# One piece's low part, cut between the two choices of experts or behind the slot numbers

**Trace summary.** One profiled execution on the slowest core, in us unless ns is written; L12 is line 12 of the kernel. 1 busy time (PEld: TensorE's weight loads), 2 busy tenths in 40 slices (PEclk: granted clock), 3 DMA queues, 4 the chain that ended last, 5 costly groups with the idle time before them and its releaser, 6 DMA issues.

```text
span 2853.8 us, 33891 instructions
## 1 busy us (share of the span) xinstructions
PE 2738.2 (96%) x13658; PEld 2184.8 (77%) x13658; DVE 1739.1 (61%) x2518; ACT 1294.9 (45%) x1946; POOL 427.0 (15%) x248
## 2 busy tenths in 40 slices
PE   7999899999999999999999999999999699999998
PEld 3577566777888888887788877787888588887777
DVE  5777555477444454446344426633343799999998
ACT  3531868242221111226354346524442477777775
POOL 1000450004000000014000000000000257333333
PEclk9999999999999999999999999999999899999999
DMA  8311200021111111104001130210022899999996
GB/s 319 118 60 60 100 31 1 30 74 59 46 58 45 45 60 45 45 30 147 17 1 46 58 118 16 89 45 15 1 69 95 309 358 383 386 384 383 375 375 253
DMA packets 121701, 367.40 MB, mean 129 GB/s; under 512 B 14698, under 2 KB 48776, under 8 KB 96960
## 3 DMA queue, kind: packets, MB, share of 16 engines
q1 hardware_dynamic: 105280, 335.44, 31.9%
q0 software_dynamic: 16256, 29.71, 2.9%
HBM read 360.88 MB, written 29.38 MB: 137 GB/s over the span
## 4 chain that ended last, share of the span: by engine, by line
PE 69%; DMA 11%; DVE 11%; ACT 6%; issue 2%; POOL 0%; SPq 0%; POOLq 0%; DVEq 0%; ACTq 0%
PE PS L181 64%; PE PS L192 4%; DMA MR<-in_w_e_up 4%; DMA MR<-in_w_e_gate 3%; DMA MR<-in_w_e_down 3%; DVE ML L3486 3%; ACT MH L3481 1%; PE PS L643 1%; DVE ST L509 1%; DVE BIG L503 0%; ACT BIG L1104 0%; DVE XR L1862 0%; DMA BIG<-in_w_ada 0%; DVE CWL L3014 0%; ACT FWH L1730 0%
## 5 line engine op out<-in xcount | busy, mean ns | idle before, releaser
L3486 DVE TENSOR_TENSOR ML<-MR,MH 128x2048 fp32r<-128x2048 f32 x144 | 329.5, 2300 | 29.0 <-ACT MH L3481 28.9
L181 PE MATMUL PS<-MH,MX 128*128 128x512 f32 x1024 | 322.8, 397 | 12.7 <-DVE ML L3486 10.5
L3481 ACT CAST MH<-MR 128x2048 fp32r<-128x2048 f32 x144 | 275.3, 1913 | 92.7 <-DMA MR<-in_w_e_up 44.6
L181 PE MATMUL PS<-BIG 128*64 128x128 f32 (+12 forms) x1616 | 244.5, 350 | 16.5 <-DVE BIG L3806 5.2
L181 PEld LDWEIGHTS PS<-MH,MX 128*128 128x128 f32 x1024 | 190.0, 190 | 58.3 <-DVE ML L3486 18.5
L181 PE MATMUL PS<-FWH,FHH 128*128 128x512 f32 x528 | 206.9, 392 | 6.5 <-DVE XR L1879 2.2
L181 PE MATMUL PS<-FXL,FWH 128*128 128x512 f32 x544 | 212.0, 390 | 0.0
L181 PE MATMUL PS<-FWH,FHL 128*128 128x512 f32 x528 | 206.1, 390 | 0.0
L181 PEld LDWEIGHTS PS<-BIG 128*64 128x64 f32 (+5 forms) x1616 | 145.0, 165 | 78.2 <-issue 51.4
L181 PE MATMUL PS<-FXH,FWH 128*128 128x512 f32 x512 | 199.8, 390 | 1.1 <-DVE FWL L1734 1.1
L181 PE MATMUL PS<-ML,MX 128*128 128x512 f32 x512 | 200.6, 392 | 0.0
(11 more groups left out here) (586 smaller groups left out, 6071.2 us busy)
## 6 DMA issues: line engine op xcount, KB each, us to landing
MR<-in_w_e_gate SPq DMA_DIRECT2D x50, 1024.0 KB, 18.0
MR<-in_w_e_up SPq DMA_DIRECT2D x48, 1024.0 KB, 21.2
MR<-in_w_e_down SPq DMA_DIRECT2D x46, 1024.0 KB, 19.4
FWR<-in_w_ff SPq DMA_DIRECT2D x32, 1024.0 KB
XR<-in_w_e_down SPq DMA_DIRECT2D x18, 1024.0 KB, 19.6
BC<-in_w_ada SPq DMA_DIRECT2D x32, 512.0 KB, 3.6
XR<-in_w_e_up SPq DMA_DIRECT2D x16, 1024.0 KB, 21.2
XR<-in_w_e_gate SPq DMA_DIRECT2D x14, 1024.0 KB, 19.4
```

The lines of the kernel that those rows point to most:

```text
L181: ins = pe.matmul(o, l, r, start=(start and n == 0), stop=(stop and n == len(pairs) - 1), skip_group_check=True)
L3481: act.copy(cut_at(MH, i), raw(i)).then_inc(e.w_hi.up(), 1)
L3486: dve.tensor_tensor(cut_at(ML, i), raw(i), cut_at(MH, i).bitcast(F32), ALU.subtract).then_inc(e.w_lo.up(), 1)
```

**Old kernel.**

| | us |
|---|---|
| median of 3 runs | 2853.93 |
| lowest and highest of the 3 | 2849.56, 2858.56 |
| the profiled execution, its own time | 2855.6 |
| its span on the core | 2853.8 |
| PE busy (share of the span) | 2738.2 (96%) |
| DVE busy | 1739.1 (61%) |
| ACT busy | 1294.9 (45%) |
| data moved, mean | 367.40 MB, 129 GB/s |

**Computes.**

```python
g_sel = jnp.argmax(p_group, axis=-1)
...
top_p, top_i = lax.top_k(jax.nn.softmax(e_logits, axis=-1), TOP_K)
...
x_pad = jnp.zeros((n_rows, d), xf.dtype).at[dest].set(xf[token_of])
...
hid = jax.nn.silu(xb @ w_gate[e]) * (xb @ w_up[e])
return hid @ w_down[e]
```

**Change tried.** The low part of piece 0 is made between the two calls of `dve_choose` instead of behind `IDX`. The wait on the `xz` rows goes with it, and a wait on the router's last transposes is added. Nothing else is different; no other engine's list changes.

```diff
@@ -3813,6 +3813,9 @@
             dve_choose(0, 6, 6)
+            V.wait_ge(*xz_out[8])
+            V.wait_ge(*rt_tr[16])
+            dve_wcut(main, 0)
             dve_choose(6, 8, 8)
...
@@ -3960,8 +3963,6 @@
         def dve_first():
             dve_route()
-            V.wait_ge(*xz_out[8])
-            dve_wcut(main, 0)
             dve_wcut(main, 1)
             dve_gates()
```

**Effect.** Change in run time: +0.27%.

The changed kernel takes 2860.14 us (median of 12 runs, 2856.21 to 2867.03), the kernel before 2852.5 us (12 runs, 2849.15 to 2858.56). The ratio is 1.0027, with a 95% interval from 1.0020 to 1.0035: 7.7 us more, between 5.7 and 10.0. The profiled execution took 2858.8 us, 2857.0 of it in the span.

The account below looks back on a forecast made before the run. Bound: the dependent chain from DVE's second choice through list and gather to PE's first product. 2.20 + 4.6 - 0.7 = +6.1 us, on the median's scale 2853.93 + 6.1 = 2860.0 us (+0.21%); range 2854 to 2867.

Parts of the forecast that it names:

- The bound and the chain: Second choice, list, gather 0, first product: each microsecond DVE spends between the choices moves all by one; experts only shift.
- Term 1: DVE between the two choices: one more 2048-wide subtraction ahead of the second choice, +2.20 us on the chain, certain.
- Term 2: DVE ahead of the moved subtraction: stands from 2228.95 until the xz rows land at 2233.55, +4.6 us.
- The two other waits: Ahead of the moved subtraction: piece 0's high part and the router's last transposes are ready before DVE comes, cost 0.
- Term 3: SP's fetches: piece 8 goes out 6.2 us earlier, piece 9 some 4.6 us later; effect on the time taken at 0.
- the stream decides: Fetches of the later experts set the end, so the delay vanishes in slack: -0.7 to -2.5 us, 2851.4 to 2853.2; chance 0.05.
- Term 4: POOL's gather of expert 0's rows: only piece 9 beside it, so 6.7 us instead of 7.41, -0.7 us.
- The rule quoted there: At gather 0: DMA engines alternate between queues packet by packet, so SP's backlog holds the gather up little; gather gain 0.
- Term 5: PE's first products of expert 0: clock already at the low level, so longer idling changes nothing, taken at 0.
- A wait without cost: Between the choices: xz rows have landed by 2228.95, leaving +1.5 us, 2855.4; chance 0.12.
- Slower by more: Gather 0 goes as gather 1 did and the slow clock covers a second dozen products: +11.0 us, 2864.9; chance 0.13.
- the bound of 0.3%: Whole time: 8.6 us, about what a measurement can tell from no change; the forecast lies 2.5 us inside it.

Follow-up runs that it names:

- e1: Changed kernel with SP writing the last residual and xz rows behind pieces 0 and 1 instead of 0 to 3; +3.4 us on before (0.9 to 6.0).
- e2: Kernel before with the two waits (xz rows, last transposes) between the choices, both subtractions left behind the list; +7.4 us on before (4.6 to 10.3).
- e3: Changed kernel with the low part of piece 1 moved between the choices too; +5.7 us on before (3.1 to 8.3).
- e7: Changed kernel with the gates ahead of the one subtraction left behind the list; +2.3 us on before (-0.3 to 4.9).
- e10: Kernel before with the gates ahead of the two subtractions and each subtraction split in quarters; -0.6 us on before (-3.1 to 2.0).
- e8: Kernel before with each of the two subtractions behind the list split into four instructions of 512; -6.0 us on before (-8.8 to -3.4).
- e9: Kernel before with each of the two subtractions behind the list split into two instructions of 1024; -2.9 us on before (-5.4 to -0.3).
- e6: Kernel before with the nine gate instructions ahead of the two subtractions behind the list, a repeat run; -4.6 us on before (-7.1 to -2.0).

**Why the prediction was right, and where it was not.**

**The bound and the chain.** Right. The list came 6.59 us late and the first product 6.54, and the experts shifted: 600.5 to 602.4 us from first product to end in all twelve traces.

**Term 1, the subtraction.** 2.20 forecast, 2.21 read after, 2.29 in e1.

**Term 2, the wait.** 4.6 forecast from a write that the trace of before did not time; 4.33 read, 4.44 in e2, 5.55 in e3. The two other waits cost nothing, as e1 shows. The value came from the landing of the write ahead on the queue and from packet sizes, which were the nearest rows; a median residual write would have said zero. That the value was met to 0.3 us is in part luck: from issue to landing the `xz` write took 11.41 to 12.70 us in the four traces that wait for it.

**Term 3, the fetches.** Right in direction and in result. Piece 8 was 6.4 us earlier and piece 9 4.4 later against the first choice (6.2 and 4.6 forecast), and neither reached the end of the program. The rival "the stream decides" fell with the result: the product came 6.54 us late and nothing behind it caught that up. What the term left out is that a fetch can get ahead of gather 0, which is the next term.

**Term 4, the gather: this step failed.** The prediction read 5.4 against 8.9 us as a half empty against a full DMA, held that with piece 8 through the gather had less beside it, and took 0.7 us off. Measured: 7.36 against 7.41, nothing. It kept the gather's instruction at 2.29 us, rightly (2.30). What it missed is that one fetch is enough: in both kernels the end of the subtraction sets off a fetch 1.35 us behind the gather's start, piece 8 before and piece 9 after, and its packets move ahead of the gather's. The runs put the rest on DVE's instruction, which lets that happen: 4.3 to 4.8 us to the transposes without a long subtraction at its start, 7.4 to 7.7 with one.

The rule quoted there (the Trainium skill, DMA: Bandwidth & Descriptors, Queues, rings and completion order) gave the better value for this term, 0, but not for the reason drawn from it, that SP's backlog should hold the gather up little. In the changed kernel 103 packets of 8 KB passed while the gather stood, six or seven for each of the 16 engines, although e7 shows a gather's packets half a microsecond behind the end of its instruction. That does not fit a turn after each 8 KB; it fits an engine that takes its share of a piece as one turn. The same section of the Trainium skill puts a packet at some 9 to 17 descriptors, drained whole before the engine switches, which agrees with this if the profile's packets are single descriptors; no run here shows that they are.

**Term 5, the clock.** 0 forecast; the first twelve products took 5.47 us in both, with PE granted 0.50 at their start. That they agree so well is luck: in some of the other traces the higher level came sooner, and the twelve took 4.39 us in e1 (granted 0.50 in 2255 to 2256, 0.99 in the next microsecond) and 4.91 in e2.

**The other rivals.** A wait without cost fell with the 4.33 us. Slower by more, by a slower gather and a longer low clock, fell with the 7.36 us of the gather and the 5.47 us of the first twelve products.

**Sum.** +6.1 forecast, +6.54 in the trace: 0.44 too low, made of 0.7 too much taken off in term 4 and 0.3 too much put on in term 2. By time +7.7 (5.7 to 10.0), which holds both. On the side of size, the forecast lay below the bound of 0.3%, and so does the result, at 0.27%, with an interval that reaches over it.

**What to carry to other kernels.**

Before a step is moved ahead of other work, time the youngest thing it waits for, not the step: here the DMA write that guards its memory lands 4.3 us after the engine arrives, and costs about twice the step itself. If a buffer's reuse hangs on a DMA, its place in the issuing queue is part of the price; issued two pieces earlier, the wait was gone (e1). And when a gather on POOL lies on the chain, look at what DVE runs in the microsecond in which it is issued: short instructions there, or long ones cut in halves, were worth 2.6 to 2.9 us of the chain. Look also at what the end of a long one sets off: here it freed the place for a fetch, and that fetch went ahead of the gather. And do both remedies at once only after a look at who runs next: in e10 they gave 0.6 us.

**What the hardware showed that was not expected.**

A VectorE subtraction of 128 x 2048 fp32 with both inputs in SBUF, begun just before a gather is issued on GpSimd, stretches the gather's own instruction from 1.10 to 2.29 us and its landing from about 4.5 to about 7.5. Cut in instructions of 512 or 1024 the same work leaves it at 1.30 or 1.23. In e10 it goes the other way: three POOL products of 3.04 us in all stretch one DVE instruction of 0.68 us to 3.99. The Trainium skill (SBUF — State Buffer, Who interferes with whom) describes the port pair that the two engines share as an exclusive lock held for a whole instruction, and the boundaries in e8 and e9 and the one long quarter in e10 agree with that. It also holds, as an inference, that such a `tensor_tensor` takes only the read side while descriptors need the write side, so that it would not delay them. Here the instruction of an indirect gather was delayed, and the measurement decides. This gather reads its list of rows (`ST`) from SBUF; whether that is why, no run here shows.

Between the kernel before and e6 the gather differs by 2.6 us, and only 1.2 of them are in its instruction. The other 1.4 lie between its end and the landing (5.1 us before, 3.7 in e6). Before, the packets of piece 8 go first there: 113 of its queue's packets move in 2242.97 to 2245.80, and none of the gather's. That a transfer issued 1 us before the end of the gather's instruction goes ahead of it, and one issued 0.2 to 0.3 us behind that end does not (e8, e9), holds for gather 0 in every trace here. The gather makes up a part of it, with 2.1 us from its first packet to landing in the changed kernel against 2.7 in e7; why stays open.
